# Each 1 MB block of a trunk step's weight stream split into two 512 KB transfers

## The chip, the cores and the metric

The kernel runs as one program on all 8 NeuronCores of one Trainium2 chip. Cores 0 to 3 compute the context tokens, cores 4 to 7 the latent tokens; each works from the device's memory alone, and none sends anything to another. The metric is the device time of the slowest core in microseconds (us), as the median of several runs.

## What is computed

One inference step of a trunk with two layers, in float32, on 128 context tokens and 256 latent tokens of width 2048. Layer 0 is an attention layer, layer 1 a convolution layer. Cut to what matters here:

```python
for layer in range(DEPTH):                       # DEPTH = 2
    shift, scale, gate = split(silu(c) @ ada_w[layer] + ada_b[layer])    # ada_w: 2 x (2048, 6144)
    h = rms_norm(x, norm_g[layer]) * (1 + scale) + shift
    if layer == 0:                               # attention
        qa, ka, va, qb, kb, vb, z = split(h @ attn_w_in)                 # (2048, 6656)
        y = concat(windowed_attention(qa, ka, va), neighbourhood_attention(qb, kb, vb))
        out = (y * silu(z)) @ attn_w_out                                 # (2048, 2048)
    else:                                        # convolution
        a, g, z = split(h @ conv_w_in)                                   # (2048, 6144)
        u = depthwise_conv31(a * sigmoid(g)) + dw_b
        out = (silu(layer_norm(u)) * silu(z)) @ conv_w_out               # (2048, 2048)
    x = x + gate * out
y = rms_norm(x, final_g)
```

The outputs are y of both token sets and the context keys and values of layer 0.

## The kernel before

**The stream.** Every core reads all weights, so its work is a stream of 228 blocks of 1 MB, each 128 partitions by 2048 float32 (a row of 8 KB in each partition). Three kinds come in the order that the string `PLAN` (L62, L63) writes out by hand: 132 blocks "w" are matmul weights (a unit `u` of 512 output columns by 4 tiles of 128 input rows), 32 blocks "m" hold shift and scale of layer 0, and 64 blocks "a" the other modulation columns. Blocks m and w lie in memory as 8 KB rows one behind the other; a row of a block a is 8 KB out of one of 24 KB. Block i goes to slot `i % RAW` of `raw`, with RAW = 7 slots of 1 MB. One semaphore per slot, `raw_in[i % RAW]` (L220), tells that the block has landed.

**Who feeds it.** SyncE (SP) issues all blocks in `feed` (L329 to L352), in the order of PLAN. Ahead of block i it waits until block i - RAW has been used: a block m or a when TensorE has read it (`vec_used`), a block w when TensorE has read the second half of its unit (`w_used`, L341). Between blocks SP issues a few small loads, such as the cached values (L367, rows of 5 KB), the bias table (L376, rows of 157 floats, 628 bytes) and the last norm's vector.

**Who reads it.** A unit w is worked on in halves of 2 tiles. For each half ScalarE copies the raw weights to a rounded high part `w_hi` (L721), VectorE subtracts it and writes the low part `w_lo` over the raw weights, in the same slot (L990), and TensorE makes three matmuls of 512 columns per tile, high by high, low by high and high by low (L484 to L486). So a slot of raw is busy until the third of these has read the low part. `direct(n)` (L247) names the halves that are not split: from unit 76 on three halves of eight, all of units 110 to 115 (the last columns of the convolution layer's gate) and the last unit's first half. TensorE reads these from raw in one matmul of full precision per tile (L472). ScalarE waits for the slot's semaphore ahead of each half, TensorE for a direct half. A block m or a is read by TensorE alone, in 8 matmuls against the conditioning vector (L428, `vectors_to`).

**Order of the engines.** TensorE's order is the program's: `vectors_to(u)` puts the blocks m and a that PLAN has ahead of unit u in front of it, `unit(u)` makes its matmuls, and between units come the small matmuls of attention, transposes and so on, which write banks of `side`. ScalarE and VectorE have a `feed` of their own (L707, L976), called with a unit number between their other steps; what stands behind such a call waits until the splits up to that unit are done. In the attention stage an iteration `k` handles one head beside one unit (L620 to L638, L861 to L876, L1151 to L1176). In the convolution stage VectorE makes `conv_tile` for each of 16 channel tiles (L1226): a product of 128 x 1984 on VectorE or GpSimd (L316), and a sum over the 31 taps on VectorE (L1236), with the splits in between; ScalarE stores the transposed input in `store_u` (L903). At the end of layer 0, `update` (L1178) adds the output projection to the residual; layer 1 then needs a norm and transposes before its first unit, 68, can start.

**Stages in time, core 6.** Up to 155 us modulation vectors and the first 8 units; to 260 us keys, values and gate; to 500 us queries, attention and output projection; to 548 us the norm between the layers; to 595 us the first units of layer 1; to 743 us the convolution; then the rest of the gate, and the output projection (units 116 to 131).

Of the kernel before, what the change touches and what calls it, by code (L numbers as in the profile page):

```python
# [24 lines left out]
P = 128  # L25
D = 2048
# [21 lines left out]
N = 512  # L48
UNIT_KT = 4
HALF_KT = UNIT_KT // 2  # L50
# [72 lines left out]
def hybrid_trunk(nc, x_seq, cache_k, cache_v, params, consts, mods, ada_w, ada_b, weights, sinks, rpb_rows,  # L123
                 ln_g, ln_b, final_g, y_out, k_new, v_new):
    ctx = ExitStack()
    with ctx:
# [3 lines left out]
        def sem(name):  # L130
            return ctx.enter_context(nc.semaphore(name))
# [85 lines left out]
        normed = uT[:].rearrange("p a b -> p (a b)")  # L217
        ident, flip, valid = (const[:, c:c + P] for c in (K_ID, K_FLIP, K_VALID))

        raw_in = [sem(f"raw_in{i}") for i in range(RAW)]  # L220
        par_in = sem("params_in"); const_in = sem("consts_in"); sink_in = sem("sink_in")
        xs_in = [sem("x_seq0_in"), sem("x_seq1_in")]
        ck_in = sem("cache_k_in"); cv_in = sem("cache_v_in"); rpb_in = sem("rpb_in")
# [36 lines left out]
        def half_used(n):  # L260

            return n + 1
# [61 lines left out]
        @block.sync  # L324
        def _(sp):
            at = {"m": 0, "w": 0, "a": 0}
            by_slot = []

            def feed(w_end):  # L329

                while len(by_slot) < len(PLAN) and (at["w"] < w_end or PLAN[len(by_slot)] != "w"):
                    i = len(by_slot)
                    kind = PLAN[i]
                    if i >= RAW:
                        old, n = by_slot[i - RAW]
                        if old == "m":
                            sp.wait_ge(vec_used, n + 1)
                        elif old == "a":
                            sp.wait_ge(vec_used, M_PER * GROUPS + n + 1)
                        else:  # L340
                            sp.wait_ge(w_used, half_used(2 * n + 1))  # L341
                    n = at[kind]
                    if kind == "m":
                        src = mods[n]
                    elif kind == "a":
                        layer, part, t = ada_of(n)
                        src = ada_w[layer, t * P:(t + 1) * P, part * D:(part + 1) * D]
                    else:
                        src = weights[n]
                    sp.dma_start(raw[:, i % RAW], src).then_inc(raw_in[i % RAW], 16)  # L350
                    by_slot.append((kind, n))
                    at[kind] += 1  # L352

            sp.dma_start(par[:], params).then_inc(par_in, 16)
            sp.dma_start(const[:], consts).then_inc(const_in, 16)
            for t in range(2):
                sp.dma_start(xs[:, t], x_seq[t * P:(t + 1) * P]).then_inc(xs_in[t], 16)
            sp.dma_start(sink[:, 0:A_HEADS], sinks.broadcast_to([P, A_HEADS])).then_inc(sink_in, 16)
            sp.dma_start(ck[:], cache_k).then_inc(ck_in, 16)
            feed(14)  # L360
            bias_rows = ada_b[:, 2 * D:3 * D].rearrange("l (j n) -> l j n", j=4)
            sp.wait_ge(zeroed, 1)
            sp.dma_start(gate_bias[0:P:REP], bias_rows[0]).then_inc(gb_in, 16)

            sp.wait_ge(h_ready, KT)
            sp.wait_ge(own_ready, KT)
            sp.dma_start(v[:, 2], cache_v).then_inc(cv_in, 16)  # L367
            feed(U_Z + RAW + 2)

            chunk_done(sp, C_Z - 1)  # L370
            first = rpb_rows[0:1]
            for row, col, p0, n in ((3, GRID_W - 1, 0, GRID_W), (2, SIDE - 1, GRID_W, SIDE),
                                    (4, GRID_W - 1, GRID_W + SIDE, SIDE)):
                off = row * RPB_W + NB_KW - 1 - col
                src = bass.AP(first.tensor, off, [[1, n], [RPB_ROWS * RPB_W, B_HEADS], [1, RPB_SPAN]])
                sp.dma_start(rpb[p0:p0 + n], src).then_inc(rpb_in, 16)  # L376
            feed(FIRST_HEAD + SCALE1_AT + 2)
            sp.wait_ge(vec_ready, V_GATE0 + 1)
            sp.dma_start(gate_bias[0:P:REP], bias_rows[1]).then_inc(gb_in, 16)

            sp.wait_ge(w_used, half_used(2 * U_O - 1))
            sp.dma_start(ln_rows[0:1, 0], ln_g).then_inc(lng_in, 16)
            sp.dma_start(ln_rows[0:1, 1], ln_b).then_inc(lnb_in, 16)
            feed(U_P + 4)

            sp.wait_ge(conv_done, 4)
            sp.dma_start(fing[0:OUT], final_g.broadcast_to([OUT, D])).then_inc(fg_in, 16)
            feed(W_UNITS)
            for i in range(2):
                sp.wait_ge((fin_dve, fin_act)[i], 1)  # L390
                cols = slice(i * D // 2, (i + 1) * D // 2)
                sp.dma_start(y_out[:, cols], conv[0:OUT, cols]).then_inc(y_sent, 16)
            sp.wait_ge(y_sent, 16 * 2)
            sp.wait_ge(kn_sent, 16 * 3)
            sp.wait_ge(v_sent, 16)
# [3 lines left out]
        def _(pe):  # L399
# [13 lines left out]
            def vectors_to(u):  # L413

                while done[0] < blocks_before(u):
                    b = done[0]
                    done[0] += 1
                    i, kind = VEC_LOADS[b]
                    q = next(q for q in range(VECTORS) if b < vector_end(q))
                    start = vector_end(q - 1) if q else 0  # L420
                    if b == 0:
                        pe.wait_ge(cs_ready, 1)
                    elif b == start:
                        pe.wait_ge(vec_ready, q)
                    pe.wait_ge(raw_in[i % RAW], 16 * (i // RAW + 1))
                    for j in range(4):
                        t = 2 * (b - start) + j // 2 if kind == "m" else b - start
                        end = pe.matmul(vec_acc[REP * j:REP * (j + 1)], cs_cols[:, t], raw[:, i % RAW, j * N:(j + 1) * N],  # L428
                                        start=(b == start), stop=(b == vector_end(q) - 1))
                    end.then_inc(vec_used, 1)  # L430

            def unit(u, between=None):
# [14 lines left out]
                for half in range(2):  # L447
                    n = 2 * u + half
                    if direct(n):
                        pe.wait_ge(raw_in[W_LOADS[u] % RAW], 16 * (W_LOADS[u] // RAW + 1))  # L450
                    else:
                        wait_lo(pe, n)
                    for i in range(HALF_KT):
# [250 lines left out]
        def _(act):  # L704
            at = [0, 0]

            def feed(w_end):  # L707

                while at[1] < w_end:
                    i, u = at  # L710
                    at[0] += 1
                    if PLAN[i] != "w":
                        continue
                    at[1] += 1
                    for n in range(2 * u, 2 * u + 2):
                        if direct(n):
                            continue
                        act.wait_ge(raw_in[i % RAW], 16 * (i // RAW + 1))
                        if hi_freed(n) is not None:
                            act.wait_ge(w_used, half_used(hi_freed(n)))  # L720
                        act.activation(w_hi[:, hi_slot(n)], half_of(raw, i, n), ACT.Copy).then_inc(hi_ready, 1)  # L721
# [765 lines left out]
```

## Time and profile before

| what | value |
|---|---|
| median of 3 runs | 847.63 us (847.12 to 848.23) |
| time of the profiled execution | 850.66 us |
| span of its slowest core, core 6 | 848.8 us |
| spans of the 8 cores | 827.7 to 848.8 us |
| busy, core 6: TensorE, VectorE, ScalarE | 689.4, 472.0, 334.4 us |
| read from memory per core | 244.92 MB, 290 GB/s over the span |
| DMA issue to landing, median: blocks w, a, m | 11.7, 10.7, 19.0 us |

How to read it: times are in us from the start of the span. Engines are PE (TensorE's matmuls), PEld (its weight loads), DVE (VectorE), ACT (ScalarE), POOL (GpSimd) and SP (SyncE, which issues DMAs); a name with q is the engine's sequencer, that is, a drain or an issue. The DMA share is the mean busy share of the core's 16 DMA engines. The clock is the granted clock of TensorE as a part of full speed. A line such as `w_raw<-in_weights` names output and input. In a row of the chain, time under a name is time in which nothing else held up the end. A count such as x8 is the number of instructions merged into the row. The ends of matmuls are modelled, so that TensorE's busy time is rough.

### The profile page before, as it was taken

What the parts mean: (1) busy time and instruction counts of PE and PEld (TensorE: products, weight loads), DVE (VectorE), ACT (ScalarE), POOL (GpSimd) and SP (SyncE); (2) the same over time, 40 slices, a digit from 0 to 9 for tenths busy, and PEclk for the clock granted to TensorE, in tenths of its full rate; (3) what the DMA queues carried; (4) which work ended last, traced back from release to release, by engine and by line L of the source; (5) the groups of instructions that cost most, each with busy time, mean ns of one, the idle gap of its engine ahead of it and who ended that gap; (6) DMA issues with size and microseconds to landing.
All of it is one profiled execution on the core that took longest, in us unless ns stands there. A gap on an engine that the chain in (4) does not pass through costs nothing.

```text
span 848.8 us, 8258 instructions; the slowest of 8 cores (827.7 to 848.8 us)
## 1 busy us (share of the span) xinstructions
PE 689.4 (81%) x3056; PEld 434.4 (51%) x3056; DVE 472.0 (56%) x594; ACT 334.4 (39%) x479; POOL 46.4 (5%) x32
## 2 busy tenths in 40 slices
PE   2768587799999888798889998699486867598995
PEld 1625345566667655555556564556254545343452
DVE  1003403443346656564554464844899999971886
ACT  2502202244346555444444364534332322230674
POOL 0001101100000000000000000000212111100002
PEclk9878697799999999889999998899798989899898
DMA  9789999999999999999999999679764655479991
GB/s 280 254 251 325 318 313 334 329 307 341 345 344 309 278 343 345 323 301 336 333 340 298 316 344 343 241 264 337 275 248 165 250 193 199 158 241 332 337 364 53
DMA packets 35403, 246.31 MB, mean 290 GB/s; under 512 B 4058, under 2 KB 5114, under 8 KB 5858
## 3 DMA queue, kind: packets, MB, share of 16 engines
q1 hardware_dynamic: 35172, 245.46, 86.0%
q8 instruction: 24, 0.39, 0.2%
q10 hardware_dynamic: 192, 0.33, 0.1%
q14 instruction: 15, 0.12, 0.0%
HBM read 244.92 MB, written 0.85 MB: 290 GB/s over the span
## 4 chain that ended last, share of the span: by engine, by line
PE 46%; DMA 23%; DVE 16%; DVEq 7%; ACT 4%; ACTq 2%; issue 2%; SPq 0%
DMA w_raw<-in_weights 18%; PE acc L484 10%; PE acc L485 9%; PE acc L486 9%; PE vec_acc L428 6%; DVE w_lo L990 6%; DVE conv_t L1236 5%; DMA w_raw<-in_mods 4%; DVE work L316 3%; DVEq L1237 2%; DVEq L1231 2%; PE acc L472 2%; ACTq L837 2%; ACT w_hi L721 2%; DMA x_seq<-in_x_seq 2%
## 5 line engine op out<-in xcount | busy, mean ns | idle before, releaser
L990 DVE TENSOR_TENSOR w_lo<-w_raw,w_hi 128x1024 fp32r<-128x1024 f32 x225 | 285.4, 1313 | 131.4 <-ACT w_hi L721 126.6
L721 ACT ACTIVATE w_hi<-w_raw 128x1024 fp32r<-128x1024 f32 x225 | 226.8, 1051 | 247.9 <-DMA w_raw<-in_weights 184.4
L484 PE MATMUL acc<-w_hi,h_hi 128*128 128x512 f32 (+1 forms) x306 | 140.9, 460 | 69.4 <-DVE w_lo L990 65.9
L485 PE MATMUL acc<-w_lo,h_hi 128*128 128x512 f32 (+1 forms) x306 | 129.0, 422 | 0.0
L486 PE MATMUL acc<-w_hi,h_lo 128*128 128x512 f32 (+1 forms) x306 | 129.0, 422 | 0.0
L484 PEld LDWEIGHTS acc<-w_hi,h_hi 128*128 128x128 f32 (+1 forms) x306 | 59.1, 193 | 119.6 <-DVE w_lo L990 64.3
L428 PE MATMUL vec_acc<-w_raw,cond_cols 128*32 128x512 f32 x768 | 98.3, 618 | 14.2 <-DMA w_raw<-in_mods 14.2
L484 PE MATMUL acc<-w_hi,seq_hi 128*128 128x512 f32 x160 | 69.0, 431 | 19.8 <-DVE w_lo L990 19.8
L472 PE MATMUL acc<-w_raw,h 128*128 128x512 f32 (+1 forms) x156 | 76.7, 622 | 1.0 <-DMA w_raw<-in_weights 1.0
L486 PEld LDWEIGHTS acc<-w_hi,h_lo 128*128 128x128 f32 (+1 forms) x306 | 59.4, 194 | 18.5 <-issue 1.0
L485 PEld LDWEIGHTS acc<-w_lo,h_hi 128*128 128x128 f32 (+1 forms) x306 | 59.6, 195 | 18.0 <-issue 4.2
L485 PE MATMUL acc<-w_lo,seq_hi 128*128 128x512 f32 x160 | 66.9, 418 | 0.0
L486 PE MATMUL acc<-w_hi,seq_lo 128*128 128x512 f32 x160 | 66.4, 415 | 0.0
L316 POOL TENSOR_TENSOR final_g<-u_t,params 128x1984 f32<-128x1984 f32 x8 | 29.2, 3650 | 539.1 <-ACTq L903 469.4
L484 PEld LDWEIGHTS acc<-w_hi,seq_hi 128*128 128x128 f32 x160 | 32.4, 202 | 37.6 <-DVE w_lo L990 22.7
L428 PEld LDWEIGHTS vec_acc<-w_raw,cond_cols 128*32 128x32 f32 x768 | 18.9, 109 | 60.7 <-issue 43.2
L472 PEld LDWEIGHTS acc<-w_raw,h 128*128 128x128 f32 (+1 forms) x156 | 31.0, 202 | 32.8 <-issue 28.1
L753 ACT ACTIVATE seq_hi<-x_t 128x256 fp32r<-128x256 f32 x16 | 6.3, 417 | 92.2 <-DVE x_t L1077 92.2
L1008 DVE COPY vector_rows<-vec_acc 128x512 f32<-128x512 f32 x6 | 4.2, 692 | 67.6 <-PE vec_acc L428 67.3
L486 PEld LDWEIGHTS acc<-w_hi,seq_lo 128*128 128x128 f32 x160 | 32.3, 202 | 8.1
L485 PEld LDWEIGHTS acc<-w_lo,seq_hi 128*128 128x128 f32 x160 | 32.5, 203 | 7.2
L484 PE MATMUL acc<-w_hi,y_hi 128*128 128x512 f32 x64 | 29.1, 455 | 3.3 <-DVE w_lo L990 3.3
(158 smaller groups left out, 620.2 us busy)
## 6 DMA issues: line engine op xcount, KB each, us to landing
w_raw<-in_weights SPq DMA_DIRECT2D x132, 1024.0 KB, 11.7
w_raw<-in_ada_w SPq DMA_DIRECT2D x64, 1024.0 KB, 10.7
w_raw<-in_mods SPq DMA_DIRECT2D x32, 1024.0 KB, 19.0
x_seq<-in_x_seq SPq DMA_DIRECT2D x2, 1024.0 KB, 11.5
consts<-in_consts SPq DMA_DIRECT2D x1, 896.0 KB, 6.9
cache_k_rows<-in_cache_k SPq DMA_DIRECT2D x1, 640.0 KB, 13.7
v<-in_cache_v SPq DMA_DIRECT2D x1, 640.0 KB, 10.7
final_g<-in_final_g SPq DMA_DIRECT2D x1, 512.0 KB, 21.7
```

Of the source, the lines that this page charges most:

```text
L316: return e.tensor_tensor(products(f), moved, taps.unsqueeze(2).broadcast_to([P, TAPS, OUT]), ALU.mult)
L428: end = pe.matmul(vec_acc[REP * j:REP * (j + 1)], cs_cols[:, t], raw[:, i % RAW, j * N:(j + 1) * N], start=(b == start), stop=(b == vector ...
L472: end = pe.matmul(out, full, half_of(raw, W_LOADS[u], n)[:, cols], start=(kt == 0), stop=(kt == KT - 1))
L484: pe.matmul(out, xh, wh, start=(kt == 0), stop=False)
L485: pe.matmul(out, xh, wl, start=False, stop=False)
L486: end = pe.matmul(out, xl, wh, start=False, stop=(kt == KT - 1))
L721: act.activation(w_hi[:, hi_slot(n)], half_of(raw, i, n), ACT.Copy).then_inc(hi_ready, 1)
L837: act.drain().then_inc(pt_ready, 1)
L990: dve.tensor_tensor(half_of(w_lo, i, n), half_of(raw, i, n), w_hi[:, hi_slot(n)].bitcast(F32), ALU.subtract).then_inc(lo_ready, 1)
L1231: dve.drain()
L1236: dve.tensor_reduce(convT[:, f], products(f).rearrange("p a b -> p b a"), mybir.AxisListType.X, ALU.add)
L1237: dve.drain().then_inc(conv_sum, 1)
```

## The change

Each block is issued as two transfers, one for each half of its columns: 128 rows of 4 KB, 512 KB. Half 0 of a slot has one semaphore and half 1 another (14 in place of 7). SP waits ahead of each half of a slot that held a block w until TensorE has read that half; ahead of a slot that held a block m or a it waits once, as before, for the whole. ScalarE, and TensorE for a direct half, wait for the semaphore of the half they read; TensorE ahead of a block m or a waits for both. Order of blocks, slots, and all computation stay. The diff:

```diff
@@ -217,7 +217,7 @@
         normed = uT[:].rearrange("p a b -> p (a b)")
         ident, flip, valid = (const[:, c:c + P] for c in (K_ID, K_FLIP, K_VALID))
 
-        raw_in = [sem(f"raw_in{i}") for i in range(RAW)]
+        raw_in = [[sem(f"raw_left_in{i}") for i in range(RAW)], [sem(f"raw_right_in{i}") for i in range(RAW)]]
         par_in = sem("params_in"); const_in = sem("consts_in"); sink_in = sem("sink_in")
         xs_in = [sem("x_seq0_in"), sem("x_seq1_in")]
         ck_in = sem("cache_k_in"); cv_in = sem("cache_v_in"); rpb_in = sem("rpb_in")
@@ -331,23 +331,21 @@
                 while len(by_slot) < len(PLAN) and (at["w"] < w_end or PLAN[len(by_slot)] != "w"):
                     i = len(by_slot)
                     kind = PLAN[i]
-                    if i >= RAW:
-                        old, n = by_slot[i - RAW]
-                        if old == "m":
-                            sp.wait_ge(vec_used, n + 1)
-                        elif old == "a":
-                            sp.wait_ge(vec_used, M_PER * GROUPS + n + 1)
-                        else:
-                            sp.wait_ge(w_used, half_used(2 * n + 1))
                     n = at[kind]
-                    if kind == "m":
-                        src = mods[n]
-                    elif kind == "a":
-                        layer, part, t = ada_of(n)
-                        src = ada_w[layer, t * P:(t + 1) * P, part * D:(part + 1) * D]
+                    if kind == "a":
+                        layer, part, at_row = ada_of(n)
+                        src = ada_w[layer, at_row * P:(at_row + 1) * P, part * D:(part + 1) * D]
                     else:
-                        src = weights[n]
-                    sp.dma_start(raw[:, i % RAW], src).then_inc(raw_in[i % RAW], 16)
+                        src = mods[n] if kind == "m" else weights[n]
+                    for half in range(2):
+                        if i >= RAW:
+                            old, k = by_slot[i - RAW]
+                            if old == "w":
+                                sp.wait_ge(w_used, half_used(2 * k + half))
+                            elif half == 0:
+                                sp.wait_ge(vec_used, k + 1 + (M_PER * GROUPS if old == "a" else 0))
+                        cols = slice(half * HALF_KT * N, (half + 1) * HALF_KT * N)
+                        sp.dma_start(raw[:, i % RAW, cols], src[:, cols]).then_inc(raw_in[half][i % RAW], 16)
                     by_slot.append((kind, n))
                     at[kind] += 1
 
@@ -422,7 +420,8 @@
                         pe.wait_ge(cs_ready, 1)
                     elif b == start:
                         pe.wait_ge(vec_ready, q)
-                    pe.wait_ge(raw_in[i % RAW], 16 * (i // RAW + 1))
+                    for half in range(2):
+                        pe.wait_ge(raw_in[half][i % RAW], 16 * (i // RAW + 1))
                     for j in range(4):
                         t = 2 * (b - start) + j // 2 if kind == "m" else b - start
                         end = pe.matmul(vec_acc[REP * j:REP * (j + 1)], cs_cols[:, t], raw[:, i % RAW, j * N:(j + 1) * N],
@@ -447,7 +446,7 @@
                 for half in range(2):
                     n = 2 * u + half
                     if direct(n):
-                        pe.wait_ge(raw_in[W_LOADS[u] % RAW], 16 * (W_LOADS[u] // RAW + 1))
+                        pe.wait_ge(raw_in[half][W_LOADS[u] % RAW], 16 * (W_LOADS[u] // RAW + 1))
                     else:
                         wait_lo(pe, n)
                     for i in range(HALF_KT):
@@ -715,7 +714,7 @@
                     for n in range(2 * u, 2 * u + 2):
                         if direct(n):
                             continue
-                        act.wait_ge(raw_in[i % RAW], 16 * (i // RAW + 1))
+                        act.wait_ge(raw_in[n % 2][i % RAW], 16 * (i // RAW + 1))
                         if hi_freed(n) is not None:
                             act.wait_ge(w_used, half_used(hi_freed(n)))
                         act.activation(w_hi[:, hi_slot(n)], half_of(raw, i, n), ACT.Copy).then_inc(hi_ready, 1)
```

`half_used(n)` is the count at which TensorE is through with half n (n + 1), and HALF_KT * N is 1024 columns.

## Rows read from the trace of the kernel before

**Rows 1.** Span and mean granted TensorE clock, slowest core

```profile
core 6: 848.8 us, clock 0.904
```

**Rows 2.** The chain that ended last, page of core 6

```profile
PE 46%; DMA 23%; DVE 16%; DVEq 7%; ACT 4%; ACTq 2%; issue 2%; SPq 0%
DMA w_raw<-in_weights 18%; PE acc L484 10%; PE acc L485 9%; PE acc L486 9%; PE vec_acc L428 6%; DVE w_lo L990 6%; DVE conv_t L1236 5%; DMA w_raw<-in_mods 4%; DVE work L316 3%; DVEq L1237 2%; DVEq L1231 2%; PE acc L472 2%; ACTq L837 2%; ACT w_hi L721 2%; DMA x_seq<-in_x_seq 2%
```

**Rows 3.** Windows of core 6: us, PE, PEld, DVE, ACT, POOL, clock, DMA share, GB/s

```profile
45.00:155.00 110.00, 78.68 (x420) 44.96 (x412) 28.79 (x55) 18.80 (x37) 8.91 (x12) 0.78 0.98 315
200.00:250.00 50.00, 50.00 (x241) 34.37 (x240) 18.89 (x16) 18.45 (x23) 0.00 (x0) 1.00 1.00 344
260.00:500.00 240.00, 209.44 (x1024) 140.01 (x1017) 136.17 (x240) 123.61 (x191) 0.00 (x0) 0.95 0.98 320
350.00:500.00 150.00, 131.21 (x692) 83.08 (x691) 76.68 (x173) 68.90 (x131) 0.00 (x0) 0.94 0.97 322
560.00:595.00 35.00, 32.12 (x135) 20.15 (x135) 13.89 (x12) 14.88 (x15) 0.00 (x0) 1.00 0.99 333
600.00:740.00 140.00, 101.39 (x309) 65.62 (x310) 135.58 (x74) 39.36 (x48) 25.67 (x7) 0.85 0.57 207
750.00:786.00 36.00, 32.54 (x122) 11.80 (x120) 12.19 (x20) 9.22 (x13) 0.00 (x0) 0.99 0.98 323
```

**Rows 4.** Finer windows of core 6, the same columns

```profile
550.00:560.00 10.00, 10.00 (x44) 6.17 (x43) 6.44 (x6) 4.02 (x4) 0.00 (x0) 0.83 0.42 138
...
740.00:750.00 10.00, 7.21 (x26) 3.44 (x25) 8.91 (x9) 2.79 (x6) 0.00 (x0) 0.83 0.42 152
```

**Rows 5.** Chain of core 6, end of the first layer: start us, us, what

```profile
493.42 11.06 DMA w_raw<-in_weights
...
504.50 1.07 ACT w_hi L721
...
505.59 2.36 DVE w_lo L990 x2
```

**Rows 6.** The same chain, start of the second layer

```profile
548.37 0.79 PE acc L484
...
558.68 10.93 DMA w_raw<-in_weights
...
575.06 18.24 DMA w_raw<-in_weights
...
593.46 2.45 ACTq L903
```

**Rows 7.** The same chain, end of the convolution and what follows

```profile
745.20 3.13 PE acc L472 x4
...
763.38 15.42 DMA w_raw<-in_weights
...
786.36 0.66 PE acc L484
```

**Rows 8.** ScalarE in order of time, core 6: start us, us, what

```profile
783.95 2.00 ACT L721 ACTIVATE w_hi<-w_raw 128x1024 fp32r<-128x1024 f32 x2 [6.45 <-DMA w_raw<-in_weights]
```

**Rows 9.** SyncE's DMA instructions in order of time, core 6

```profile
199.13 0.34 SPq L367 DMA_DIRECT2D v<-in_cache_v  x1
...
267.33 2.15 SPq L376 DMA_DIRECT2D rpb<-in_rpb_rows  x3
...
553.72 0.33 SPq L350 DMA_DIRECT2D w_raw<-in_ada_w  x1
...
748.36 0.33 SPq L350 DMA_DIRECT2D w_raw<-in_ada_w  x1
```

**Rows 10.** Windows that hold transfers with other rows, or no neighbour

```profile
200.00:210.00 10.00, 10.00 (x48) 7.17 (x47) 4.72 (x4) 4.10 (x6) 0.00 (x0) 1.00 1.00 343
...
276.00:280.00 4.00, 4.00 (x19) 3.30 (x19) 4.00 (x5) 3.67 (x4) 0.00 (x0) 1.00 0.98 110
...
824.00:826.00 2.00, 2.00 (x11) 1.14 (x9) 1.77 (x2) 1.75 (x2) 0.00 (x0) 1.00 1.00 422
```

## The prediction

> **What bounds the kernel now.** First the spans: core 6 ends last [rows 1], so its trace is read. Next the chain that ended last [rows 2]: TensorE holds 46% of it, transfers 23%, and of these w_raw from in_weights and in_mods together 22%, some 185 us. That is no price yet: a chain that runs through a transfer may stand for a rate or for a delay, and a transfer cut in two changes only the delay. So I read the DMA share and GB/s by stage [rows 3]. In 45:155, 260:500, 560:595 and 750:786 the 16 DMA engines are busy 0.98 to 0.99 of the time at 315 to 333 GB/s: the stream's rate is the bound, TensorE has gaps, and no order of issuing makes bytes come sooner. In 200:250 TensorE is busy all 50 us while the DMA share is 1.00 at 344 GB/s: both are full. In 600:740 VectorE is busy 135.6 of 140 us and the DMA share is 0.57: the convolution holds the end. From 786 on the chain holds mostly TensorE. What can be won thus lies at the edges between stages: where DMA engines stand idle because all slots are full (a freed half would give them work sooner), and where another engine waits for the last byte of a block though it wants the first half first.
>
> **The parts of the change.** The stream keeps its 228 blocks, bytes, slots and order. There are 228 more DMA instructions on SP, 16 more engine shares with a semaphore write each per block, and rows of 4 KB in place of 8 KB, so 8 more packets per DMA engine and block.
>
> *The edge at 504 us* [rows 5]. The block issued at 493.42 lands at 504.48; ScalarE splits half 0 (1.07 us), VectorE takes both halves (2.36 us for the two, 1.18 each), then come the residual and the norm. With halves, half 0 lands half a block's time before the end. A block takes 1.05 MB / 320 GB/s = 3.3 us [rows 3], so that is 1.6 us earlier, enough for ScalarE's 1.07. After the last byte ScalarE's half 1 and one VectorE piece remain. Gain 1.2 us.
>
> *The edge at 548 us* [rows 4, 6, 9]. All slots are full while the norm runs; in 550:560 the DMA share is 0.42. Unit 68 starts at 548.37 and SP issues the next block at 553.72, when its second half is through: 5.35 us. Half freed, 0.5 MB can be asked for some 2.6 us earlier, while the DMA engines stand still. They then have half a block behind them, 1.6 us, and as the stretch is bound by its rate until 593 this is kept (the waits of 10.93 and 18.24 us in the chain are queues, not delays). Out of the stretch ScalarE's in-order queue carries the two splits and then store_u, which starts at 593.46: one split fewer behind the last landing, 1.0 us. Gain 2.6, taken as 2.5 us.
>
> *The edge at 745 us* [rows 4, 7, 8, 9]. Again the slots are full (740:750 has a share of 0.42). The unit's direct half runs from 745.20 for 3.13 us, and only at 748.36 does SP issue. With halves 0.5 MB is asked for at 745.2: 1.5 us of head start, kept through the stretch to 786 (share 0.98). At its end ScalarE splits unit 116 at 783.95 as it lands and TensorE goes on at 786.36. Its first half would be there 1.5 us before its second, and TensorE needs just that. Together 3.0 us. The wait of TensorE for a direct half earlier in this stretch is inside the same queue and counts for nothing more.
>
> *The attention stage* [rows 3]. In 350:500 the share of 0.97 leaves 150 x 0.03 = 4.5 us idle. Here w halves are freed sooner, and one split fewer stands ahead of the softmax's copies. But blocks a, three in five, are still freed whole, and the neighbour core draws on the same stream of memory: I take 1.0 of the bounds 0 and 4.5.
>
> *The start*, to 155 us, consists of blocks m, which are needed whole and freed whole: 0. *The convolution*: VectorE is the bound, and its splits do not wait for landings: 0. *The tail*: the last block is issued at 820 and TensorE works to 840: 0.
>
> *SP* [rows 9]. An issue takes 0.33 us; two a block, with their waits, are some 1.2 us against 3.3 us that the block moves. Hidden; SP has nothing else of weight queued behind.
>
> *More waits on TensorE*: one more for each of 96 blocks m and a. No row shows the price. Some 16 of them lie where TensorE is the bound (155 to 260 us); from below 0, from above the 0.2 us that a first matmul behind such a block takes more than the next, 3 us in all. I take 0.8 us, near the lower end, since the semaphores have long come.
>
> *Smaller rows and transfers* [rows 10]. This price decides the sign. Lower bound 0: the cached values, 640 KB in rows of 5 KB, were issued at 199.13 [rows 9] and landed 10.7 us later, so they lie in 200:210, which moved 343 GB/s, as much as 200:250 with its 8 KB rows. Upper bound: the bias table, rows of 628 bytes, issued at 267.33 [rows 9], brings 276:280 down to 110 GB/s. That is 628 x 16 / 110 = 91 ns a packet, where the bytes alone at 344 GB/s take 29: 62 ns for being a packet. Times 8 more packets a block, times 128 blocks in the four rate-bound stretches (GB/s times length [rows 3]: 33 + 73 + 11 + 11), that is 63 us. A row of 4 KB is far nearer to 5 KB than to 628 bytes, so I take 0. There is room to hide it as well: 824:826 moved 422 GB/s, so an engine's own limit lies over 20% above the 344 GB/s that the busy stretches get.
>
> The sum: 1.2 + 2.5 + 3.0 + 1.0 - 0.8 = 6.9 us less. Against the profiled execution, 850.66 us (span 848.8 and 1.9 around it), that is 843.8; that execution is 3.0 us over the median of 847.63, so the forecast for the median is 840.7 us.
>
> **Where the skill speaks against it.** The Trainium skill (DMA: Bandwidth & Descriptors, Rules for kernel authors) asks for at least 1 MiB per DMA, and the same page (Anatomy of one DMA) gives a transfer a fixed 2.0 us. If that were paid in series, the second transfers of 128 blocks would add 256 us, an estimate from that page. For a full queue the trace does not bear this out: 1 MB transfers run at a share of 1.00 in 200:250 [rows 3], with nothing left between them.
>
> **Rivals.**
>
> *A. Faster by more* (0.10). The attention stage is bound by the delay of its loop, not by the rate: 4.5 us come back in place of 1.0, and a shorter stop ahead of 786.36 spares TensorE some of the slow matmuls behind it (0.66 us for the first). With some 3 us for that: 847.6 - 13.4 = 834. Against it: the shares near 1.
>
> *B. Nothing to see* (0.16). The two cores of a pair reach the edges within a few us of each other, and 0.5 MB won by one is lost by the other. Then the two head starts of 1.5 us and the attention term go, and a small price per packet of 2 ns (2 us in all) takes most of the rest: about 846.8 (847.6 - 6.9 + 3.1 + 1.0 + 2.0). For it: the rates of 320 and 333 GB/s at shares near 1 say that something outside the core's own engines sets the rate.
>
> *C. Slower* (0.24). Each packet costs its engine time of its own also when memory is the limit, place: the four rate-bound stretches. The point at which it decides is 6.9 us / (128 x 8) = 6.7 ns a packet, a ninth of what the bias table's rows show. At 15 ns, a quarter of it, the price is 15.4 us: 847.6 - 6.9 + 15.4 = 856. For it: 276:280; against it: 200:210 [rows 10]. The Trainium skill (DMA: Bandwidth & Descriptors, Why small descriptors are slow) names a fixed overhead of some 3 cycles per packet, which it holds worth removing only for descriptors of 256 bytes or less; by that rule C stays small.
>
> *D. The freed half is not used* (in B's chance): SP issues in order, so where the slot ahead held a block a, the half waits behind it. PLAN has a block w at both edges' first slot, so I give this little.
>
> **The numbers.** Forecast 0.50, A 0.10, B 0.16, C 0.24. The forecast's own range is 837 to 845. The range for 8 in 10 takes in A and C's 15 ns: 833 to 856; beyond it lie the larger prices of C, and little below. Within 0.2% (1.7 us, about what a measurement of this kernel can tell from no change) lie two thirds of B and a little of C: same 0.14. Faster 0.62, with A, the forecast and the better part of B; slower 0.24.
>
> **What would show it.** Right: SP's first issue behind the norm comes near 551 instead of 553.72, and that behind the convolution near 745 instead of 748.36; between the landing and the work behind it stands one split, not two; VectorE's stretch of the convolution starts 4 to 6 us earlier and is as long as before; GB/s in the four stretches stays at 315 to 333. Wrong: GB/s there falls by over 2% at a share near 1 (C); or the edges move and the GB/s fall just as much that the convolution starts when it did (B). A gain above 10 us with the attention stage shorter by 4 us or more would speak for A.

## The result, and the profile after

The changed kernel takes 872.1 us (median of 4 runs) against 847.9 us: ratio 1.027, 95% interval 1.024 to 1.030, so 24 us slower. (One of the four runs, 894.5 us, was in a slower state of the chip; it counts in the median and in no ratio, and the ratios below are all of fast runs.) The forecast of 840.7 us and the range to 856 us are missed on the wrong side. The profiled execution took 871.7 us, and core 5 ended last.

The page of the changed kernel, span, DMA queue, chain and issues:

```profile
span 869.8 us, 8575 instructions; the slowest of 8 cores (843.1 to 869.8 us)
...
DMA packets 68238, 246.36 MB, mean 283 GB/s; under 512 B 7706, under 2 KB 8762, under 8 KB 67874
...
q1 hardware_dynamic: 68004, 245.48, 87.8%
...
PE 40%; DMA 29%; DVE 16%; DVEq 7%; ACT 4%; issue 2%; SPq 1%; ACTq 1%
...
w_raw<-in_weights SPq DMA_DIRECT2D x264, 512.0 KB, 13.6
```

The same lines of the kernel before:

```profile
DMA packets 35403, 246.31 MB, mean 290 GB/s; under 512 B 4058, under 2 KB 5114, under 8 KB 5858
...
q1 hardware_dynamic: 35172, 245.46, 86.0%
```

The chain [rows 2] had 46% TensorE and 23% transfers; it is now 40% and 29%. Bytes are the same, packets went from 35,403 to 68,238, and the 16 DMA engines are busy 87.8% of 869.8, 764 us each, for what took 86.0% of 848.8, 730 us.

Windows of core 5 of the changed kernel (columns as in [rows 3]):

```profile
45.00:155.00 110.00, 76.43 (x404) 42.27 (x396) 26.91 (x48) 18.52 (x36) 8.92 (x12) 0.79 0.96 309
200.00:250.00 50.00, 50.00 (x241) 34.37 (x240) 16.98 (x14) 18.74 (x23) 0.00 (x0) 1.00 0.99 326
260.00:500.00 240.00, 205.98 (x999) 137.70 (x999) 133.76 (x235) 120.68 (x182) 0.00 (x0) 0.94 0.98 318
575.00:610.00 35.00, 32.06 (x130) 19.29 (x129) 14.16 (x12) 14.40 (x14) 0.00 (x0) 0.98 0.99 320
765.00:800.00 35.00, 33.54 (x122) 12.20 (x122) 11.66 (x22) 8.11 (x12) 0.00 (x0) 0.97 0.97 307
800.00:829.00 29.00, 25.93 (x100) 13.03 (x100) 23.18 (x25) 18.60 (x22) 0.00 (x0) 0.94 1.01 302
```

In 200:250 the DMA share is 0.99 (1.00 before), but 326 GB/s came in place of 344 [rows 3]; as a mean of the eight cores it is 327 in place of 338, with three cores that hardly moved; in the stretch behind the norm it is 320 in place of 333, behind the convolution 307 in place of 323. The engines are as busy and move less. The loss lies in every stage that the stream bounds, and reaches into a stage that it did not bound: behind 808 the chain of the changed kernel runs through two more transfers (start us, us, what), where the chain of the kernel before has none behind 778.80, the end of the transfer of 763.38 [rows 7]:

```profile
808.28 23.60 DMA w_raw<-in_weights
...
837.29 15.77 DMA w_raw<-in_weights
```

Set against each other on all eight cores, the mean length of each stage in us (each end is the last or first start of one group of instructions: the last scaling of x_t, the first and last product of probabilities and values, the first and last sum over the taps, the last copy of ScalarE):

```
                        to 155  to 357  attention  to conv  conv   to end
before                   152.2   204.6     119.3     116.3   141.4    98.8
changed                  158.8   210.0     122.1     119.5   141.4   102.9
```

That adds up to 22.2 us: 6.6 in the stage of blocks m, 5.4, 2.8, 3.2, nothing in the convolution, 4.1 at the end.

SP's issues at the edges moved as forecast, each against the unit whose slot it waits for, though the stages themselves start later. The first issue behind the norm, and the start of its unit in the chain:

```profile
555.99 1.69 SPq L348 DMA_DIRECT2D w_raw<-in_weights  x2
565.30 2.50 SPq L348 DMA_DIRECT2D w_raw<-in_ada_w  x2
```

```profile
562.34 0.79 PE acc L483
```

SP issues 2.96 us behind the unit's start (548.37 to 553.72, 5.35 us, before [rows 6, 9]). (The unit is 70, not 68: units 68 and 69 run while the norm's last groups are still coming. The working is the same.) Behind the convolution SP issues as the unit's direct half starts, where it waited for its end before (745.20 and 748.36 [rows 7, 9]); engines in order of time:

```profile
760.91 1.88 PE L471 MATMUL acc<-w_raw,h 128*128 128x512 f32 x4
```

```profile
761.11 2.04 SPq L348 DMA_DIRECT2D w_raw<-in_ada_w  x2
```

### The profile page after: what moved, and what is told of

Its sections match the earlier page's. It is cut to its first block, busy times and chain, and to the rows that moved or that the text cites. A ratio compares the mean times of both kernels' runs of the same rounds, so it can differ in the third digit from the quotient of the medians.

```text
span 869.8 us, 8575 instructions; the slowest of 8 cores (843.1 to 869.8 us)
## 1 busy us (share of the span) xinstructions
PE 695.1 (80%) x3056; PEld 434.0 (50%) x3056; DVE 476.8 (55%) x594; ACT 341.8 (39%) x479; POOL 47.4 (5%) x32
## 2 busy tenths in 40 slices
DMA packets 68238, 246.36 MB, mean 283 GB/s; under 512 B 7706, under 2 KB 8762, under 8 KB 67874
## 3 DMA queue, kind: packets, MB, share of 16 engines
q1 hardware_dynamic: 68004, 245.48, 87.8%
## 4 chain that ended last, share of the span: by engine, by line
PE 40%; DMA 29%; DVE 16%; DVEq 7%; ACT 4%; issue 2%; SPq 1%; ACTq 1%
DMA w_raw<-in_weights 21%; PE acc L483 9%; PE acc L484 8%; PE acc L485 8%; PE vec_acc L427 6%; DVE w_lo L989 5%; DMA w_raw<-in_mods 5%; DVE conv_t L1235 5%; DVE work L316 3%; ACT w_hi L720 3%; DVEq L1230 2%; DVEq L1236 2%; DMA w_raw<-in_ada_w 2%; PE acc L471 2%; DMA x_seq<-in_x_seq 2%
## 5 line engine op out<-in xcount | busy, mean ns | idle before, releaser
L989 DVE TENSOR_TENSOR w_lo<-w_raw,w_hi 128x1024 fp32r<-128x1024 f32 x225 | 289.7, 1316 | 144.0 <-ACT w_hi L720 137.0
L720 ACT ACTIVATE w_hi<-w_raw 128x1024 fp32r<-128x1024 f32 x225 | 234.4, 1055 | 261.8 <-DMA w_raw<-in_weights 197.2
L483 PE MATMUL acc<-w_hi,h_hi 128*128 128x512 f32 (+1 forms) x306 | 142.7, 466 | 75.9 <-DVE w_lo L989 72.0
L427 PE MATMUL vec_acc<-w_raw,cond_cols 128*32 128x512 f32 x768 | 101.9, 635 | 19.3 <-DMA w_raw<-in_mods 18.1
```

The source lines that it names most:

```text
L483: pe.matmul(out, xh, wh, start=(kt == 0), stop=False)
L989: dve.tensor_tensor(half_of(w_lo, i, n), half_of(raw, i, n), w_hi[:, hi_slot(n)].bitcast(F32), ALU.subtract).then_inc(lo_ready, 1)
```

## The experiments

Ratios are to the kernel before on the same chip, with 95% intervals.

**e1: the same rows, smaller, in one transfer.**

```diff
-sp.dma_start(raw[:, i % RAW], src).then_inc(raw_in[i % RAW], 16)
+to, src = (r.rearrange("p (h c) -> p h c", h=2) for r in (raw[:, i % RAW], src))
+sp.dma_start(to, src).then_inc(raw_in[i % RAW], 16)
```

> The kernel before with one edit: each 1 MB block stays one transfer with one semaphore, but is described as 128 x 2 rows of 4 KB. Theory R (the price is per row: a DMA engine needs a time of its own for each packet, also where memory is the limit): all of the price without the gain at the edges, so 875 to 880 us, and the engines' share times span rises from 730 us (86.0% of 848.8) to about 760 us, as in the changed kernel (87.8% of 869.8 = 764 us). Theory T (the price is per transfer: a completion, 16 semaphore writes, a tail on each engine): 848 us, share times span 730 us. If the two rows of a partition are joined on the way, the packets under 8 KB stay at some 5,900 and the run tells nothing.

Ratio 1.000 (0.995 to 1.005). The page shows why it tells nothing of rows: the packets are as many as before, so the two rows of a partition, which lie side by side, went out as one.

```profile
DMA packets 35403, 246.31 MB, mean 288 GB/s; under 512 B 4058, under 2 KB 5114, under 8 KB 5858
```

**e2: two transfers, rows of 8 KB.**

```diff
-sp.dma_start(raw[:, i % RAW], src).then_inc(raw_in[i % RAW], 16)
+for odd in range(2):
+    sp.dma_start(raw[odd:P:2, i % RAW], src[odd:P:2]).then_inc(raw_in[i % RAW], 16)
```

(and waits for 32 in place of 16.)

> The kernel before with one edit: each 1 MB block comes in two transfers of 512 KB, one for the even partitions and one for the odd ones, so rows stay 8 KB; both count on one semaphore and everyone waits for both, and a slot is freed whole as before. Theory T (per transfer): all of the price without the gain, 870 to 880 us. Theory R (per row): 848 to 852 us, with only the semaphore writes added (228 x 16).

Ratio 1.003 (0.997 to 1.008). Theory T falls: it asked for 870 us or more, and 228 more transfers with their semaphore writes cost at most 0.8%, perhaps nothing.

**e3: the change without its gain.**

```diff
-sp.wait_ge(w_used, half_used(2 * k + half))
+sp.wait_ge(w_used, half_used(2 * k + 1))
```

and ScalarE and TensorE wait for both semaphores ahead of either half.

> The changed kernel with its gain taken out: the same two transfers of 4 KB rows, but SP issues both when the whole slot is free and every reader waits for both. The difference to the changed kernel (872.1) is what the halves bring. Theory R or T with the gain as I worked it out: 872 + 7 = 879 us. Rival O (the finer freeing itself does the harm, for instance by deeper queues against the neighbour core): below 872, down to 848.

Ratio 1.036 (1.028 to 1.045), 882.0 us. Rival O falls. The price of the cut looks larger than the change's loss of 2.7%, so that the halves give something back; as the two intervals overlap and the chips differ, f2 and f3 below decide it.

**e4: only blocks w in halves.** Blocks m and a go whole on the first semaphore of their slot.

```diff
-for half in range(2):
+if not is_split(i):                      # is_split: PLAN[i] == "w"
+    ...
+    sp.dma_start(raw[:, i % RAW], src).then_inc(raw_in[0][i % RAW], 16)
+for half in range(2 if is_split(i) else 0):
```

> The changed kernel, but only the 132 blocks w come in halves; the 96 blocks m and a, which are used and freed whole, stay one transfer of 8 KB rows. Price in proportion to the blocks that are cut: the part to 155 us (mostly m) is back to that of before, 6 us, and in the attention stage three of five blocks are whole. Theory R: about 872 - 10 = 860 us. If the price came from something else than the number of rows or transfers, 872.

Ratio 1.015 (1.008 to 1.022), 865.4 us; 860 against 847.9 had been 1.014. The price follows the blocks that are cut: the first stage, mostly blocks m and now whole again, takes 152.8 us as a mean of the cores (152.2 before, 158.8 changed).

**e5: the halves apart in memory.** The host lays each block m and w out as [2, 128, 1024].

```diff
+def by_half(blocks):
+    return np.ascontiguousarray(blocks.reshape(-1, P, 2, HALF_KT * N).transpose(0, 2, 1, 3))
-sp.dma_start(raw[:, i % RAW, cols], src[:, cols]).then_inc(...)
+part_ = src[:, cols] if kind == "a" else src[half]
+sp.dma_start(raw[:, i % RAW, cols], part_).then_inc(...)
```

> The changed kernel, but blocks m and w lie in memory as two halves of 512 KB, each 128 rows of 4 KB one behind the other; blocks a as before. Rows and transfers are as in the changed kernel, only the step from row to row in memory is 4 KB in place of 8 KB. Theory R (price per 4 KB row): as the changed kernel, ratio 1.025 to 1.030. Rival A (the price is in the addresses: reading every second 4 KB): the price goes for 164 of 228 blocks and the gain stays, ratio 0.99 to 1.00.

Ratio 1.016 (1.011 to 1.022): between the two theories. Rows and transfers are as in the changed kernel, and yet a good third of the loss has gone. Blocks a still lie 24 KB from row to row here.

**e6: one transfer of 256 rows of 4 KB that can't be joined,** from the layout of e5, for blocks m and w.

```diff
+to, src = to.rearrange("p (h c) -> p h c", h=2), src.rearrange("h p c -> p h c")
```

> The kernel before with blocks m and w apart in memory as two halves, fetched in one transfer of 256 rows of 4 KB that can't be joined; blocks a are untouched, one semaphore per slot, slots freed whole. What my first run meant to try. Theory R: the price of 1.036 that the halves without their gain showed, times 164 of 228 blocks: ratio 1.026, with packets under 8 KB near 47,800. Rival T2 (it needs two transfers AND small rows, such as a completion of 16 writes per 8 rows): ratio 1.00 to 1.01. Rival A: 1.00.

Ratio 1.007 (1.004 to 1.010). Here the two rows of a partition stay apart (47,842 packets under 8 KB), so this is a price of rows: 0.7% for 164 blocks, a quarter of what theory R asked.

```profile
DMA packets 56395, 246.31 MB, mean 289 GB/s; under 512 B 4058, under 2 KB 5114, under 8 KB 47842
...
q1 hardware_dynamic: 56164, 245.46, 86.9%
```

The DMA engines are busy 86.9% of 853.4, 742 us; 12 us over 730 for 164 x 8 more rows each is 9 ns a row, from one profiled execution of each kernel.

**e7: quarters, rows of 2 KB,** four transfers a block.

> The changed kernel with each half fetched in two transfers of 256 KB and rows of 2 KB. A dose: 32 rows per engine and block in place of 16 (changed) and 8 (before). Theory R, linear in the number of rows: 8 more rows cost 3.6%, so 24 more cost 10.8%, less 0.9% for the gain: ratio 1.10. If only the bytes in flight or the edge from 8 KB to 4 KB mattered: 1.03 to 1.05.

Ratio 1.067 (1.061 to 1.072). Not linear in the rows (1.10), and more than if rows below 8 KB were all alike. But the run is not a dose of rows alone. Its chain, and SP's four issues of one block:

```profile
PE 34%; DMA 26%; DVE 14%; SPq 11%; DVEq 7%; ACT 5%; issue 2%; ACTq 1%
```

```profile
204.65 4.08 SPq L349 DMA_DIRECT2D w_raw<-in_ada_w  x4
```

SP's own issuing holds 11% of the chain, against 1% in the changed kernel; four issues took 4.08 us where the bytes of a block take some 3.3 us. How much of the 6.7% is rows and addresses stays open.

**e8: halves at the edges only,** `is_split: 146 <= i < 171 or 203 <= i < 213`.

> The changed kernel with the halves only for the 35 blocks at the edges of stages (PLAN positions 146 to 170 and 203 to 212, all kinds), all others whole with 8 KB rows. The gain as I worked it out for the three edges, 6.7 us, less the price of 35 blocks at 30.5 us / 228 = 0.13 us each, 4.7 us: ratio 0.998. If the edges bring nothing and the 0.9% between the changed kernel and the one with halves waited whole comes from the attention stage: ratio 1.005.

Ratio 1.005 (1.002 to 1.007). I took this to mean that the edges bring nothing; f2, f3, g2 and g3 below say otherwise.

**f1: the stream alone.** All computation is left out; stages differ only in the fetch of a block, for instance

```python
def halves_step_8k(to, b, sem):          # as in the changed kernel
    for h in range(2):
        sp.dma_start(to[:, h * H:(h + 1) * H], weights[24 + b][:, h * H:(h + 1) * H]).then_inc(sem, 16)
def halves_apart(to, b, sem):
    for h in range(2):
        sp.dma_start(to[:, h * H:(h + 1) * H], apart[b, h]).then_inc(sem, 16)
```

> Leaves out all computation: only SP fetches blocks of 1 MB with four in flight, 24 blocks in each of nine stages, one after the other: (1) whole, rows of 8 KB; (2) two transfers of 4 KB rows, 8 KB from row to row in memory, as in the changed kernel; (3) two transfers of 4 KB rows one behind the other in memory; (4) two transfers of even and odd partitions, rows of 8 KB; (5) one transfer of 4 KB rows that alternates between two places in memory; (6) one transfer of 4 KB rows, each behind the last but for a gap of 256 bytes; (7) four transfers of 2 KB rows; (8) as 1; (9) as 2. Theory R (rows): 1, 4 and 8 equal at some 330 to 345 GB/s with both cores of a pair at work, 2, 3, 5, 6 and 9 all 4 to 6% below, 7 some 12 to 15% below. Theory A (addresses): 3, 5 and 6 as 1, only 2, 7 and 9 below. Theory T (transfers): 4 below as well. Mixed: 6 and 5 below 1 by about 1.5%, 3 by 2.5%, 2 by 4%.

Windows of core 1, each inside one of stages 2 to 8 (us, busy DVE, POOL, clock, DMA share, GB/s):

```profile
81.00:160.00 79.00, 0.00 (x0) 0.00 (x0) 1.00 0.98 312
165.00:238.00 73.00, 0.00 (x0) 0.00 (x0) 1.00 0.99 329
243.00:314.00 71.00, 0.00 (x0) 0.00 (x0) 1.00 0.98 336
319.00:392.00 73.00, 0.00 (x0) 0.00 (x0) 1.00 0.98 326
397.00:472.00 75.00, 0.00 (x0) 0.00 (x0) 1.00 0.97 323
477.00:557.00 80.00, 0.00 (x0) 0.00 (x0) 1.00 0.98 300
563.00:634.00 71.00, 0.00 (x0) 0.00 (x0) 1.00 0.98 338
```

```
us for 24 blocks, mean of 8 cores (smallest, largest)
1 whole                80.0 (79.3, 80.8)    8 whole again             77.0 (75.8, 78.2)
2 halves, step 8 KB    86.6 (83.2, 91.0)    9 halves, step 8 KB again 82.7 (80.9, 84.5)
3 halves apart         79.5 (77.6, 81.2)    4 even and odd, 8 KB rows 76.6 (75.9, 77.2)
5 one, two places      78.8 (78.2, 79.4)    6 one, gap of 256 bytes   79.4 (78.4, 80.6)
7 quarters, step 8 KB  85.5 (84.3, 86.9)
```

The first stage holds the start. Against 76.6 and 77.0 rows of 4 KB cost some 2.5 us, 3%, in stages 3, 5 and 6, whatever the number of transfers. With 8 KB from row to row in memory it is 7 to 12%, and quarters cost no more than halves there. So the larger part of the price is in the addresses. The places written on the core are the same in stages 2 and 3, so it is the reading side. Stage 4 reads rows of 8 KB that are 16 KB apart, and costs nothing (76.6 us).

**f2, f3, f4: on one chip.** f2 is the changed kernel, f3 is e3 again, f4 is f3 with the layout of e5.

> The changed kernel once more, on the same chip as the next two, to set it beside them: ratio 1.027.

> As e3, beside the changed kernel on one chip. What the halves bring is the difference: as I worked it out 0.8% (ratio 1.035). If the edges bring nothing (the reading of e8): 1.027, no difference. The start of the convolution and the time from its end to the end of the kernel tell which edge.

> As f3, but with the halves of blocks m and w one behind the other in memory, as in e5: the price without the gain. Mixed theory (a part of the price is in the addresses): 0.8 to 1.2% below f3. Theory R alone: equal to f3.

Ratios 1.028 (1.024 to 1.033), 1.040 (1.036 to 1.045) and 1.024 (1.019 to 1.030). So the halves bring 1.2%, give or take half a point, 10.4 us between the medians of 889.2 and 878.8; and putting the halves of blocks m and w apart takes 1.6 points off the price. The stages, as above:

```
                        to 155  to 357  attention  to conv  conv   to end
f2 changed               161.7   211.8     124.1     119.2   141.6   102.8
f3 waited whole          162.4   214.4     128.1     122.1   141.5   103.0
f4 waited whole, apart   155.2   213.9     126.8     118.2   141.5   101.4
```

f2 against f3: 0.7, 2.6, 4.0, 2.9, 0 and 0.2 us. f4 gives the first stage, all blocks m, 7.2 us back. (One profiled execution each; the attention stage differs by 2.4 us in place of 4.0 between e3 and the first changed kernel, on two chips.)

**g1: the stream with other steps.**

> Leaves out all computation, as f1: nine stages of 24 blocks with four in flight: (1) whole; (2) halves, 8 KB from row to row; (3) halves, 12 KB; (4) halves, 8 KB and 256 bytes; (5) halves, 24 KB (out of the modulation weights, as blocks a); (6) whole, 24 KB; (7) halves apart, 4 KB; (8) whole, seven in flight, 28 blocks; (9) halves with 8 KB, seven in flight, 28 blocks. f1 had 77 us for whole, 79.5 for apart, 87 for halves with 8 KB. Theory A1 (all rows of a transfer agree in one address bit, that of 4 KB, so that it finds only a part of the memory ready): 3 as 7, 79.5; 5 as 2, 87; 4 in between, as every 16th row changes; 6 as 1. Theory A2 (a read of 4 KB that leaves the next 4 KB costs, whatever the step): 2, 3, 4, 5 all 87. Rival Q (a short queue is what costs): 9 takes 28/24 of 77, 90, like 8. A1 and A2: 9 takes 101.

Windows of core 1 inside stages 1 to 7:

```profile
5.00:74.00 69.00, 0.00 (x0) 0.00 (x0) 1.00 1.00 334
80.00:160.00 80.00, 0.00 (x0) 0.00 (x0) 1.00 0.98 304
166.00:239.00 73.00, 0.00 (x0) 0.00 (x0) 1.00 0.97 323
244.00:318.00 74.00, 0.00 (x0) 0.00 (x0) 1.00 0.97 325
324.00:399.00 75.00, 0.00 (x0) 0.00 (x0) 1.00 0.98 328
404.00:476.00 72.00, 0.00 (x0) 0.00 (x0) 1.00 0.97 332
481.00:554.00 73.00, 0.00 (x0) 0.00 (x0) 1.00 0.98 332
```

```
us, mean of 8 cores (smallest, largest), 24 blocks unless said
1 whole, step 8 KB         78.2 (77.6, 78.9)   5 halves, step 24 KB       80.6 (79.9, 81.2)
2 halves, step 8 KB        84.5 (81.8, 87.8)   6 whole, step 24 KB        75.6 (74.2, 78.0)
3 halves, step 12 KB       77.5 (76.5, 78.5)   7 halves apart             78.5 (77.5, 79.3)
4 halves, step 8 KB + 256  79.6 (79.1, 81.1)
8 whole, seven in flight, 28 blocks   88.0     9 halves, step 8 KB, so    95.2 (93.6, 96.6)
```

A2 falls: halves that leave the next 8 KB unread (step 12 KB) cost nothing to speak of. A1 holds for 8 and 12 KB; at 24 KB it foretold 87, and 80.6 came, 5 us over stage 6. Rival Q falls: with seven in flight the halves still take 8% longer (95.2 to 88.0).

**g2, g3, g4: halves without the costly addresses.** A block that is cut comes out of a copy laid out by halves, blocks a too.

```diff
-sp.dma_start(raw[:, i % RAW, cols], src[:, cols]).then_inc(...)
+src = (ada_apart if kind == "a" else mods_apart if kind == "m" else weights_apart)[n, half]
+sp.dma_start(raw[:, i % RAW, cols], src).then_inc(...)
```

> As e8, halves only at the edges (PLAN positions 142 to 170 and 203 to 212, 39 blocks), now with the halves of these blocks one behind the other in memory. Gain 6.7 to 10 us, price 39 blocks at 2.5 us / 24 = 0.10 us each, 4.1 us: ratio 0.993 to 0.997. If the edges bring nothing: 1.004.

> As g2, but only the ten blocks that the trace of before has at the edges: those issued first behind a stop and those that are waited for last (PLAN positions 144 to 147, 160, 161, 170, 203, 204, 212). Price 1 us, gain up to 6.7: ratio 0.993. If the gain lies in the attention stage or needs all halves: 1.000.

> The changed kernel with all blocks, a too, in halves that lie one behind the other in memory. f4 without the gain had 1.024 with the 64 blocks a still at the costly addresses. By f1 the price of 228 blocks is 0.10 us each where the rate is the bound, and the gain is 1.2%: ratio 1.000 to 1.006. If it stays at 1.015 (e5), the addresses of blocks a do not matter.

g2 0.996 (0.993 to 0.999), g3 0.995 (0.991 to 0.998), g4 0.999 (0.996 to 1.002). The last is the whole change with no other edit than the order of the bytes in memory: from 1.027 to no difference. Its page has the packets of the changed kernel, and the DMA engines busy 87.0% of 852.2, 741 us, in place of 764:

```profile
DMA packets 68238, 246.36 MB, mean 289 GB/s; under 512 B 7706, under 2 KB 8762, under 8 KB 67874
...
q1 hardware_dynamic: 68004, 245.48, 87.0%
```

g3, with ten blocks cut, beats the kernel before by some 4.5 us. (Between e8 and g2 two things differ: the layout, and blocks 142 to 145, which g2 cuts as well.)

## Why the prediction was wrong

**The step that failed: "Smaller rows and transfers", priced at 0.** It measured 3.6 and 4.0% (e3, f3), 30 to 34 us. It splits by the runs. All 228 blocks cut and apart, with the gain, stand at 0.999 (g4); with the gain of 1.2% (f2 and f3) taken off, rows of 4 KB and second transfers cost some 1.1%, about 10 us, of which the second transfers alone are 0.3% at an interval that holds zero (e2) and the rows 0.7% for 164 blocks (e6). The rest, 4.0 - 1.1 = 2.9%, some 25 us, are addresses: 1.6 for blocks m and w (f3 and f4, on one chip), 1.3 left for blocks a (e5 and g4, on two chips, differ by 1.7). These sums mix chips and carry about half a point each way. Which part is largest does not hang on them: g4 alone takes 2.8 points away by the layout.

**Why the bounds did not catch it.** The cached values [rows 10] were near in size, 5 KB, and I took the row for that. But their rows lie one behind the other in memory, and what the change brought was rows of 4 KB that are 8 KB apart. The row matched the change in the quantity that I had named and not in the one that mattered. It could not have shown the price of rows either: 640 KB in rows of 5 KB are 3 packets more for each DMA engine than in rows of 8 KB, by e6's 9 ns some 0.03 us in a window of 10 us, which is 1 GB/s of 344. The lower bound of 0 was the row's resolution and not a price of nothing. The upper bound, 63 us, did hold the price, for another reason.

**"There is room to hide it"** failed too. 824:826 with 422 GB/s [rows 10] shows what the engines can do, and I read the distance to 344 as idle strength. Yet the DMA share at 344 was 1.00, and e6 added 9 ns of busy time for each new row and lost 0.7%. This fits an engine's own time that adds to its waiting for memory, in place of being covered by it; that memory gives rows of 4 KB more slowly would fit as well, and no run tells the two apart.

**Rival C** had the sign and the place, all rate-bound stretches with GB/s down at a share near 1, and what I had put down as its mark was found (344 to 326; 338 to 327 as a mean of the cores). Its mechanism, a price per packet, explains a quarter to a third: 9 ns a row (e6), above the 6.7 ns at which it was to decide, and below its 15 ns and 15.4 us, where the whole price is 30 to 34 us. It had 0.24, and no rival named the addresses. Against C I held the cached values, wrongly.

**Size of a transfer or place of its rows.** The time moved as the Trainium skill's rule of 1 MiB per DMA (DMA: Bandwidth & Descriptors, Rules for kernel authors) would have it, but not by the size: e2's transfers of 512 KB stand at 1.003, at an interval that holds 1. Closer is another section of the same page of the Trainium skill, Latency and other measured facts. On the step from row to row in memory it has 207 GB/s at 512 KiB and about half of that at 4 and 8 MiB, the full rate back with 4 KiB of padding and not with 192 bytes, and it calls the cause an inference. Here the step was 8 KB; 4 KB more (g1, stage 3) gave the rate back likewise, but 256 bytes gave most of it too (stage 4, 79.6 us against 84.5 and 77.5).

**Rivals A and B.** A's mark, a gain above 10 us with an attention stage shorter by 4 us, is there between f3 and f2 (by one execution of each), but A held that nothing else would happen. B falls: g2 and g3 are faster with halves at the edges alone (0.996 and 0.995, intervals below 1), so what one core wins is not all lost by its neighbour.

**The gain** was right in its mechanism, a size off, and partly elsewhere. Forecast 6.9 us net; f2 against f3 gives 10.4, and g3's ten blocks alone some 4.5. By stages of f2 and f3: attention 4.0 (taken 1.0, of bounds 0 to 4.5), the two edges round the norm 2.9 (forecast 1.2 + 2.5), the end 0.2 (forecast 3.0), 3.3 in the first two stages (forecast 0). With the slower stream the end waits for blocks that it did not wait for before, as the chain at 808 shows; so 3.0 us was not tried in the state it was worked out for. The mechanism, a half asked for and used ahead of the other, is what the issues at 565.30 and 761.11 show; that forecast and measured gain lie within 3.5 us of each other is in part luck, as the parts miss both ways.

**The other steps.** The convolution stayed at 141.4 us. In 200:250, where TensorE bounds, it made 241 matmuls before and after: the added waits cost nothing that shows, against 0.8 us taken. SP's issues stayed hidden in the main: 1% of the chain, and g4 has as many of them at 0.999. 128 rate-bound blocks were too few: once the rate falls by 5%, the tail behind 786 is bound by it as well.

**Open.** Why a step of 8 KB costs most, one of 24 KB less and one of 12 KB nothing. That all rows of a transfer then agree in an address bit fits 8 and 12 KB and not the size at 24; no run looked at the memory itself. The step alone does not do it: rows of 8 KB cost nothing that shows 16 KB apart (e2; f1, stage 4), nor 24 KB apart (g1, stage 6).

## What to carry to other kernels

Cutting a transfer by columns changes three things: the number of transfers, the length of a row, and the step between rows in memory. Price each by a row of the trace that has just that, and where none has the step, lay the pieces out one behind the other before judging the idea. At a DMA share of 1.00 do not take an addition as free because the rate lies below the engines' best: shorter rows were not, second transfers were as far as the noise tells. Ask of a row that is to prove a price of nothing how large a price it could show. And cut the blocks that are waited for at the edges first: ten of them brought 4.5 us, all 228, with their halves apart, no difference.

## What the runs showed of the hardware

Fetching the same 1 MB blocks on all eight cores, halves of 4 KB rows at a step of 8 KB in memory ran 7 to 12% slower than whole blocks, 4 KB rows one behind the other about 3%, and 2 KB rows at 8 KB no worse than 4 KB rows at 8 KB (85.5 and 82.7 to 86.6 us). Halves at a step of 12 KB took 77.5 us, at 8 KB and 256 bytes 79.6, at 24 KB 80.6, apart 78.5, at 8 KB 84.5 (g1). 456 transfers of 512 KB with 8 KB rows ran like 228 of 1 MB (1.003). Two rows that lie side by side on both sides of a transfer go out as one packet (e1).
